# Expert rows U and V fetched as one row of 8 KB, with weights formed per four slots

## The diff under test

Host code lays U and V side by side, so that an expert is one row of 8 KB. One indirect DMA per slot fetches 1 MB into a ring of nine buffers, and a buffer is free again after its combine. The GELU and the weights are formed for four slots at a time, the softmax gates ahead per head with the exponent and its sum on ScalarE. The top-k is a generator whose steps stand between the dots, two steps per dot. Pieces of the last tile's projection, of the scores of heads and of later tiles stand between combines. Six diagonals are kept in place of four. The last four slots of a layer (before: five) are combined on VectorE. The router weights come in four transfers.

```diff
-RING = 8
-DIAGS = 4
+RING = 9
+DIAGS = 6
+GRP = 4
...
-            for g in range(STEPS + 1):
-                for j in range(TOPK):
...
-                        nc.gpsimd.indirect_dma_start(m.ur[:, b, :], None, u_flat, bass.IndirectOffsetOnAxis(ap=e, axis=0)).then_inc(s.ud[b].h, 16)
...
-                        nc.gpsimd.indirect_dma_start(m.vr[:, b, :], None, v_flat, bass.IndirectOffsetOnAxis(ap=e, axis=0)).then_inc(s.vd[b].h, 16)
+            for n in range(N):
+                g, j = divmod(n, TOPK)
+                if j == 0:
+                    pool.wait_ge(s.ix.h, s.ix.at(g + 1))
+                if n == 0 and rows:
+                    pool.wait_ge(so.tp.h, so.tp.at(TILES))
+                if n == RING - 1:
+                    pool.wait_ge(so.mm.h, so.mm.at(2 * last))
+                if n >= RING:
+                    pool.wait_ge(s.vfree.h, s.vfree.at(n - RING + 1))
+                e = m.idx[:, g // PH % 2, (g % PH) * TOPK + j:(g % PH) * TOPK + j + 1]
+                nc.gpsimd.indirect_dma_start(m.uv[n % RING], None, uv_flat, bass.IndirectOffsetOnAxis(ap=e, axis=0)).then_inc(s.ud[n % RING].h, 16)
...
+            def dot(n):
+                u = m.uv[n % RING][:, 0:D]
+                dve.wait_ge(s.ud[n % RING].h, landed(n))
+                nc.vector.tensor_tensor_reduce(u, u, m.h2p[:, :], 1.0, 0.0, ALU.mult, ALU.add, m.d32[:, col(n):col(n) + 1]).then_inc(s.ufree.h, 1)
+
+            def before_exp(q):
+                c = slice(col(GRP * q), col(GRP * q) + GRP)
+                g, j = divmod(GRP * q, TOPK)
+                d, e = m.d32[:, c], m.e32[:, c]
+                dve.wait_ge(s.ufree.h, s.ufree.at(GRP * (q + 1)))
+                ch(nc.vector.scalar_tensor_tensor(out=e, in0=d, scalar=0.044715, in1=d, op0=ALU.mult, op1=ALU.mult))
+                ch(nc.vector.scalar_tensor_tensor(out=e, in0=e, scalar=1.0, in1=d, op0=ALU.add, op1=ALU.mult))
+                nc.vector.tensor_scalar(e, e, -50.0, None, ALU.max).then_inc(s.smx.h, 1)
+                return ch.mark(nc.vector.tensor_tensor(d, d, m.gt[:, g % 4, j:j + GRP], ALU.mult))
+
+            def after_exp(q, k):
+                c = slice(col(GRP * q), col(GRP * q) + GRP)
+                d, e = m.d32[:, c], m.e32[:, c]
+                ch.until(k)
+                if q >= 2 * TOPK // GRP:
+                    dve.wait_ge(s.dg.h, s.dg.at(GRP * (q + 1) - 2 * TOPK))
+                dve.wait_ge(s.sme.h, s.sme.at(q + 1))
+                ch(nc.vector.tensor_scalar(e, e, 1.0, None, ALU.add))
+                ch(nc.vector.reciprocal(e, e))
+                nc.vector.tensor_tensor(m.w32[:, c], d, e, ALU.mult).then_inc(s.wr.h, 1)
...
+            open_group = None
             for g in range(STEPS):
...
+                ahead = topk(g + 2) if g + 2 < STEPS else ()
+                for j in range(TOPK):
+                    n = g * TOPK + j
+                    dot(n)
+                    if n % GRP == 0 and n:
+                        after_exp(n // GRP - 1, open_group)
+                    if n % GRP == GRP - 1:
+                        open_group = before_exp(n // GRP)
+                    if g != 2 or j >= 6:
+                        for _ in zip(range(3 if g == 2 else 2), ahead):
+                            pass
+                    if g == 1 and j == 8:
+                        projected(4)
+                    if i == 1 and j == 10 and t >= 1:
+                        added(t - 1)
+                    if i == 2 and j == 4 and t < last:
+                        normed(t + 1)
...
+            def group(q):
+                c = slice(col(GRP * q), col(GRP * q) + GRP)
+                act.wait_ge(s.smx.h, s.smx.at(q + 1))
+                nc.scalar.activation(m.e32[:, c], m.e32[:, c], ACT.Exp, scale=-2.0 * GELU_C).then_inc(s.sme.h, 1)
+                if q == GROUPS_N - 1:
+                    return
+                act.wait_ge(s.wr.h, s.wr.at(q + 1))
+                for n in range(GRP * q, GRP * (q + 1)):
+                    if n >= DIAGS:
+                        act.wait_ge(s.vfree.h, s.vfree.at(n + 1 - DIAGS))
+                    nc.scalar.activation(m.dgb[:, n % DIAGS, :], m.ident[:, :], ACT.Copy, scale=m.w32[:, col(n):col(n) + 1]).then_inc(s.dg.h, 1)
...
+            def combine(n):
+                o, b = m.acc[n // SLOTS % 2], n % RING
+                pe.wait_ge(s.dg.h, s.dg.at(n + 1))
+                pe.wait_ge(s.ud[b].h, landed(n))
+                for k in range(2):
+                    q = nc.tensor.matmul(o[:, k * 512:(k + 1) * 512], m.dgb[:, n % DIAGS, :], m.uv[b][:, D + k * 512:D + (k + 1) * 512],
+                                         start=(n % SLOTS == 0), stop=(n % SLOTS == SLOTS - 1 or n == BY_PE - 1), skip_group_check=True)
+                q.then_inc(s.vfree.h, 1)
...
+            for n in range(BY_PE):
+                g, j = divmod(n, TOPK)
                 t, i = divmod(g, PH)
...
+                combine(n)
+                if g == 0:
+                    project_piece(last, j // KC, j % KC)
+                if g in (1, 2) and j < KC:
+                    score_piece(0, g + 1, j)
+                if 3 <= i < 7 and t < last and j % 2 == 0:
+                    score_piece(t + 1, i - 3, j // 2)
+                if i == 2 and j == 12 and t < last:
                     turn(t + 1)
...
+    host["p_uv"] = np.concatenate([np.asarray(inputs["p_u"]), np.asarray(inputs["p_v"])], axis=2)
```

More of the change, by code:

```diff
@@ L76, in __call__, with mark, until @@
         self.eng.wait_ge(self.sem.h, self.n)
+    def mark(self, ins):
+        ins.then_inc(self.sem.h, 1)
+        self.n = self.n + 1
+        return self.n
+    def until(self, n):
+        self.eng.wait_ge(self.sem.h, n)
     def close(self):
@@ L394, in router_weights @@
         sp.dma_start(m.bcp[:, k, :], m.mod[l * 12 + 3 + k:l * 12 + 4 + k, :].to_broadcast([P, D])).then_inc(m.sems.pbc.h, 16)
-    sp.dma_start(m.wqA[:, :, :], m.wqk_rows[l][:, 0:12, :]).then_inc(m.sems.pw.h, 16)
-    sp.dma_start(m.wqB[:, :, :], m.wqk_rows[l][:, 12:16, :]).then_inc(m.sems.pw.h, 16)
+    for n in range(2):
+        sp.dma_start(m.wqk[n], m.wqk_rows[l][:, 4 * n:4 * n + 4, :]).then_inc(m.sems.pw[n].h, 16)
 def project_and_peer(nc, m, l, out):
@@ L404, in project_and_peer, with landed, col @@
     rows = m.rows
-    u_flat, v_flat = m.p_u.rearrange("l e d -> (l e) d"), m.p_v.rearrange("l e d -> (l e) d")
+    uv_flat = m.p_uv.rearrange("l e d -> (l e) d")
     x, ps = m.x, m.ps
     STEPS = TILES * PH
+    N = STEPS * TOPK
+    GROUPS_N = N // GRP
+    BY_PE = N - GRP
     bcs = (s.bc, s.bc1)
[L409 to L414, removed]
+    early = not out
+    last = TILES - 1
     def bank(t):
         return 6 if t % 2 == 0 else 0
+    def landed(n):
+        return s.ud[n % RING].at(16 * (n // RING + 1))
+    def col(n):
+        return n % (2 * TOPK)
     with nc.Block() as block:
@@ L423, in _ @@
             router_weights(m, sp, l)
+            for n in range(2):
+                sp.wait_ge(so.mm.h, so.mm.at(2 * TILES - 1 + n))
+                sp.dma_start(m.wqk[2 + n], m.wqk_rows[l][:, 8 + 4 * n:12 + 4 * n, :]).then_inc(s.pw[2 + n].h, 16)
+            sp.wait_ge(s.phr.h, s.phr.at(1))
+            for k in range(2):
+                sp.dma_start(m.bcp[:, k, :], m.mod[l * 12 + 9 + k:l * 12 + 10 + k, :].to_broadcast([P, D])).then_inc(s.pbc.h, 16)
             sp.wait_ge(so.ev.h, so.ev.at(2 * TILES))
@@ L517, in topk @@
[L517 to L520 removed]
+                    a, rest = S[:, p * P:(p + 1) * P], m.cs2[:, p * P:(p + 1) * P]
+                    top, at = m.tv[:, p, :], m.ti[:, p, :]
@@ new lines, in topk @@
+                    k = ch.mark(nc.vector.max(top[:, 0:8], a))
+                    yield
+                    ch.until(k)
+                    nc.vector.max_index(at[:, 0:8], top[:, 0:8], a)
+                    k = ch.mark(nc.vector.match_replace(rest, top[:, 0:8], a, LOWEST))
+                    yield
+                    ch.until(k)
+                    k = ch.mark(nc.vector.max(top[:, 8:16], rest))
+                    yield
+                    ch.until(k)
+                    k = ch.mark(nc.vector.max_index(at[:, 8:16], top[:, 8:16], rest))
@@ new lines, in topk @@
+                    yield
+                ch.until(k)
+                nc.vector.tensor_copy(m.tif[:, :, :], m.ti[:, :, :])
+                k = ch.mark(nc.vector.tensor_tensor(m.cs[:, :].rearrange("p (a b) -> p a b", a=TOPK),
+                                                    m.tv[:, 0, :].unsqueeze(2).to_broadcast([P, TOPK, TOPK]),
+                                                    m.tv[:, 1, :].unsqueeze(1).to_broadcast([P, TOPK, TOPK]), ALU.add))
+                yield
+                ch.until(k)
@@ new lines, in topk @@
+                if g >= 2:
+                    dve.wait_ge(s.gx.h, s.gx.at(g - 1))
+                k = ch.mark(nc.vector.max(bv[:, 0:8], m.cs[:, :]))
+                yield
+                ch.until(k)
+                nc.vector.tensor_scalar(m.nb[:, g % 2, :], bv[:, 0:1], -1.0, None, ALU.mult)
```

(214 more changed lines are left out.)

163 lines of the change are left out of this document (41 added, 122 removed).

## What the kernel has to compute

```python
def peer(h, P, l):
    ...
    q = (x @ P['p_w_q'][l]).reshape(m, PEER_HEADS, 2, PEER_DKEY)
    s = jnp.einsum('mhpd,hpnd->mhpn', q, P['p_sub_keys'][l]).astype(F32)
    top_s, top_i = lax.top_k(s, PEER_TOPK)
    ...
    best_s, best_pos = lax.top_k(cand_s, PEER_TOPK)
    expert = jnp.take_along_axis(cand_e, best_pos, axis=-1)
    gate = jax.nn.softmax(best_s, axis=-1)
    u, v = P['p_u'][l], P['p_v'][l]
    def block(args):
        xb, eb, gb = args
        act = jax.nn.gelu(jnp.einsum('pd,phkd->phk', xb, u[eb]).astype(F32)) * gb
        return jnp.einsum('phk,phkd->pd', act.astype(xb.dtype), v[eb])
    ...
```

## Where the time went without the edit

| what | value |
|---|---|
| time, median of 3 (lowest to highest) | 4847.84 us (4845.53 to 4850.51) |
| profiled execution, its span | 4844.9 us |
| TensorE busy | 3902.5 us (81%) |
| VectorE busy | 3122.0 us (64%) |
| GpSimd busy | 2751.4 us (57%) |
| ScalarE busy | 1059.2 us (22%) |
| GpSimd's DMA queue | 1347.38 MB, 70.6% of 16 engines' span |

### Its profile

One profiled execution on the slowest core, in us unless ns is written; L12 is line 12 of the kernel. 1 busy time (PEld: TensorE's weight loads), 2 busy tenths in 40 slices (PEclk: granted clock), 3 DMA queues, 4 the chain that ended last, 5 costly groups with the idle time before them and its releaser, 6 DMA issues. The chain is left out here.

```text
span 4844.9 us, 42012 instructions
## 1 busy us (share of the span) xinstructions
PE 3902.5 (81%) x11980; PEld 1815.1 (37%) x11980; DVE 3122.0 (64%) x8296; ACT 1059.2 (22%) x2830; POOL 2751.4 (57%) x2982
## 2 busy tenths in 40 slices
PE   6786797877977878877689997788878779778777
PEld 4445552322322323322256665433323223223222
DVE  0144767777677677777346666577777776776774
ACT  2212421111111111111145554111111111111111
POOL 0112417777777777777532232067777777777776
PEclk8887999999999999999899998899999999999999
DMA  9332549999999999999901101299999999999999
GB/s 377 124 112 91 181 167 400 390 409 406 389 409 407 389 407 394 409 397 403 345 24 49 48 25 38 115 364 397 400 402 392 409 401 394 409 403 393 409 409 367
DMA packets 462545, 1508.44 MB, mean 311 GB/s; under 512 B 52994, under 2 KB 102218, under 8 KB 459516
## 3 DMA queue, kind: packets, MB, share of 16 engines
q0 software_dynamic: 372832, 1347.38, 70.6%
q1 hardware_dynamic: 87196, 141.82, 8.5%
q10 hardware_dynamic: 2304, 16.78, 0.8%
HBM read 1484.84 MB, written 20.94 MB: 311 GB/s over the span
## 5 line engine op out<-in xcount | busy, mean ns | idle before, releaser
L785 PE MATMUL psall<-work 128*128 128x512 f32 x5080 | 2425.4, 608 | 655.2 <-DMA work<-in_p_v,idx 583.6
L555 DVE CUSTOM_DVE_ANT_0 work<-work,psall 128x1024 f32<-128x1024 f32 x1280 | 1517.5, 1219 | 841.5 <-DMA work<-in_p_u,idx 841.0
L785 PEld LDWEIGHTS psall<-work 128*128 128x128 f32 x5080 | 884.7, 190 | 2188.5 <-issue 1118.7
L455 POOL DMA_INDIRECT work<-in_p_u,idx x1280 | 1220.0, 953 | 746.1 <-issue 335.1
L463 POOL DMA_INDIRECT work<-in_p_v,idx x1280 | 1222.1, 955 | 489.1 <-issue 321.1
L686 ACT ACTIVATE work<-ident,work 128x128 f32<-128x128 f32 x1270 | 483.4, 399 | 1910.6 <-PE psall L785 1878.7
L1597 PE MATMUL psall<-work 128*128 128x512 f32 x640 | 283.7, 596 | 15.3 <-ACT work L1689 11.5
L724 PE MATMUL psall<-work 128*128 128x512 f32 x640 | 278.2, 592 | 0.0
L724 PEld LDWEIGHTS psall<-work 128*128 128x128 f32 x640 | 121.6, 190 | 153.1 <-issue 153.1
L1597 PEld LDWEIGHTS psall<-work 128*128 128x128 f32 x640 | 119.3, 191 | 151.5 <-issue 151.5
L1570 POOL TENSOR_SCALAR work<-work 128x256 f32<-128x256 f32 x40 | 33.8, 844 | 240.6 <-ACT work L1681 240.6
(11 more groups left out here) (296 smaller groups left out, 3825.0 us busy)
## 6 DMA issues: line engine op xcount, KB each, us to landing
work<-in_w_ada SPq DMA_DIRECT2D x96, 384.0 KB, 5.3
work<-in_p_u,idx POOLq DMA_INDIRECT x1280, 8.1
work<-in_p_v,idx POOLq DMA_INDIRECT x1280, 8.1
work<-in_o_w_in SPq DMA_DIRECT2D x40, 512.0 KB, 7.3
work<-in_p_w_qT SPq DMA_DIRECT2D x32, 512.0 KB, 8.1
wqk_rows<-work ACTq DMA_DIRECT2D x16, 1024.0 KB, 7.7
work<-in_w_ada SPq DMA_DIRECT2D x16, 768.0 KB, 10.0
work<-wqk_rows SPq DMA_DIRECT2D x2, 6144.0 KB, 19.5
```

Source lines behind the costliest of these rows:

```text
L455: nc.gpsimd.indirect_dma_start(m.ur[:, b, :], None, u_flat, bass.IndirectOffsetOnAxis(ap=e, axis=0)).then_inc(s.ud[b].h, 16)
L555: nc.vector.tensor_tensor_reduce(m.ur[:, b, :], m.ur[:, b, :], m.h2p[:, :], 1.0, 0.0, ALU.mult, ALU.add, m.d16[:, j:j + 1]).then_inc(s.ufr ...
L785: q = nc.tensor.matmul(o[:, k * 512:(k + 1) * 512], m.dgb[:, j % DIAGS, :], m.vr[:, b, k * 512:(k + 1) * 512], start=(i == 0 and j == 0), ...
```

## On the chip

The kernel now needs 0.6% more time.

The changed kernel takes 4874.86 us (median of 4; 4868.74 to 4890.61) against 4849.18 us before: a ratio of 1.006, 95% interval 1.0043 to 1.0076. It is slower by about 26 us, and not faster by 101 us as forecast.

The account below looks back on a forecast made before the run. The prediction took the transfers to bound the gather stretch. From 4848 us it subtracted 121 for faster gathers and added 20 for longer VectorE stretches, giving about 4747 us, range 4660 to 4855.

Parts of the forecast that it names:

- The bound: In the gather stretch the transfers set the time: DMA engines always busy (share 1.01) at 400 GB/s, TensorE, VectorE and GpSimd less.
- the 415 assumed: Gather rate in GB/s expected with packets half as many and twice as long, in place of 400.
- The prediction's 121 us: Gather time to be saved: 1342 MB in 3234 us at 415 GB/s, in place of 3355 us at 400.
- the turn of the ring: One round of nine gather buffers, put at 22.5 us: held about 14.5, eight left; disturbances to cost 20 us in all.
- the reckoned hold: Time a slot stays held, from its group of four landing to its combine: about 14.5 us by estimate.
- the 8 left for it: Microseconds of a buffer's 22.5 us round left for the next gather's issue and flight.
- The long VectorE stretches: Longer VectorE work once a tile within the gathers, to cost about 2 us each time, 20 in all.
- The strongest way to the other side: In the gathers, flight 8 us plus hold 17 make 25 us: gathers 3556, kernel about 5050 us; slower had chance 0.17.

## Afterwards

### Why the prediction was wrong

**The bound was right.** The transfers bound the gather stretches before, and longer rows do make them faster. A row packet of 4 KB took 162 ns (median), one of 8 KB 313 ns, 3.4% less per byte; a head's 16 slots in an undisturbed stretch went from 41.0 to 40.1 us, which is 418 GB/s, near the 415 assumed. Over 80 heads 0.9 us are 72 us, and with the long row alone undone the changed kernel took 71 us more. The prediction's 121 us were reckoned from the old mean of 400 GB/s, disturbed slices included, and so took it that the new kernel would run nearly undisturbed everywhere. That is one size that was wrong. The Trainium skill, "DMA: Bandwidth & Descriptors", Specifications, names 512 B as the size from which a transfer runs at line rate; by that the longer row would be worth nothing. The packet times and the measured 71 us decide against it.

**The step that failed is the turn of the ring.** The prediction reckoned that a buffer is held 14.5 us of a 22.5 us turn, with every combine at the old 1.9 us, and allowed 20 us in all for the gathers running dry; so it forecast gathers 101 us shorter. They came out 13 us longer (3410 us before and 3423 after, both layers, by the row packets). Weights now come for four slots at once. Before, TensorE did one slot every 2.55 us, with gaps of 0.6 us, at a granted clock of 0.99 in the last tile. After, it does four or more slots in a row and then waits 3 to 6 us for the next diagonals, and the clock there averages 0.86, a mixture of its two levels, 2.4 and 1.2 GHz. A burst that starts on the low level takes 0.85 to 1.01 us for each of its first steps in place of 0.43, so buffers come free later. From the landing of a slot to the next gather into its buffer the trace has 14.6 us on average where scores of the next tile stand between the combines and the clock reads 0.98 to 1.00 (second to fourth tile of the first layer): the reckoned hold was right there, and the way from issue to landing took 8.6 us, near the 8 left for it. In the last tile it has 15.4 us, and over 18.2 us for one slot in ten. With nine buffers the gathers then start too late: 383 GB/s in that stretch against 414 where the clock reads 1.00.

**The main cause of the lost gain is this clock**, the largest of the causes measured. With unused matmuls put into the gaps the kernel took 4822.77 us in place of 4874.86: more work on TensorE, yet 52 us faster, and faster than the kernel before (4847.21 us beside it). In the last tile of the first layer the clock rose from 0.86 to 0.95 and the rate from 383 to 396 GB/s, in that of the second from 0.88 to 0.99 and from 393 to 412; the combine matmuls' busy time fell from 2510.3 to 2384.7 us. The low clock is therefore a cause and not only a sign of starved gathers. The Trainium skill, "TensorE: Matmul & The Clock Gate", HAM oscillation — how this bites in real kernels, tells of matmul bursts that each start cold because TensorE waits for data between them; the trace agrees, with 0.86 where the gaps are 3 to 6 us, and here the wait is for weights.

**Two costs were overlooked, and a third was foreseen.** Half of the router weights, 4 MB per layer, can start only when the last projection is done, that is, within the gathers. With those transfers left out as well (and half the heads scored with the other half's weights) the kernel took 4786.37 us, 36 us less than with the gaps filled alone; the prediction didn't name them. Only 25 of the 36 lie in the first two heads, and against the kernel before these heads lost 9 and 4.5 us, so 36 is more than the later loading can be shown to cost. The work behind the last landing of a layer grew from 7.5 to 13.8 us, by the traces alone: 6 us in each layer. The long VectorE stretches are the cost that was foreseen, at 20 us: with them spread, on top of the filled gaps, the kernel took 4806.11 us, 17 us less, though only 5 of these show where they were expected.

**The sum.** The long row is worth 71 us with the gaps and 84 with the gaps filled. Against it stand 52 of the clock, 36 of the late weights, 17 of the long stretches and 12 of the two ends: 117. The balance, 33 to 46 us slower, is near the 26 measured. The agreement is in part luck: the terms were measured one on top of another and needn't add, and 36 is leaving the late weights out altogether, not loading them as early as before. With both 4 KB rows and filled gaps the kernel took 4907.09 us, so the remainder of the change costs 60 us; the last three terms make 65. In the profiled executions, 30 us apart, 13 lie in the gathers and 12 behind the last rows of the two layers. What the finer scores and the early projection pieces gain by themselves wasn't tried.

**The other side.** The strongest way to the other side had the right form, a turn of the ring too long for nine buffers, and was too harsh: it gave 5050 us, because it let the hold grow to 17 us everywhere, where the trace has 14.6 us on average with scores between the combines and 15.4 in the last tile.

### What to carry to other kernels

Forming results in groups can turn an even engine into a bursting one: before using an old duration in a new loop, look whether it was taken at a clock that the engine will keep, and compare stretches that have filler work with stretches that don't. Where buffers are held until TensorE has read them, its clock can decide the rate of the transfers, even while its mean busy share looks harmless (77% here). When a load is moved, look whether it had been in a stretch with room in the DMA engines and whether the new place has any.

### What the runs showed of the hardware

- One GpSimd instruction of an indirect transfer of 128 rows took 949 ns with 8 KB rows, and 953 and 955 ns with 4 KB rows: twice the bytes in as many rows cost it nothing.
- In stretches with the low rate more single 8 KB packets lasted 500 ns to over 1 us in the records, against a median of 313 ns: 3.0% of them in the last tile at 383 GB/s, 0.8% in the stretch at 414. With unused matmuls in TensorE's gaps, what packets over 332 ns took beyond that fell from 113 to 73 us (summed and divided by 16 engines). So a DMA share near 1 doesn't show that the transfers ran at their best: with 4 KB rows put back it read 0.99 in the last tile, at 381 GB/s.
- TensorE's granted clock read 0.99 in a stretch with gaps of mostly 0.6 us between slots, 212.18 of 280 us busy, and 0.86 in one with gaps of 3 to 6 us between bursts, 214.62 of 280 us busy: the two differ in how the idle time is spread and hardly in how much there is.
